# In the past loop SyncE asks for the rows of the tile two on ahead of a tile's turn

## The chip, the cores and the metric

The kernel runs on all 8 cores of one Trainium2 chip. The time is the device time of the slowest core, in microseconds (us). Before the change it is 413.9 us, the median of three runs (412.03 to 417.0). One execution was profiled, of 415.35 us; its slowest core, core 7, spans 413.6 us from its first to its last instruction. All rows are of core 7 where no other core is named.

## The reference

One layer of a streaming encoder over 4096 frames of width 1024. The rows are normalised and projected by one matrix whose columns feed three groups of heads. The first group, gated linear attention, carries a state over the whole sequence, in chunks of 64 frames; a frame reads the state at the end of its own chunk.

```python
h = rms_norm(x, g_norm[l])
proj = h @ w_in[l]
(gq, gk, gv, gz, g_lr, sq, sk, sv, sz, xq, xz) = jnp.split(proj, split_idx, axis=-1)
log_a = jax.nn.log_sigmoid((g_lr @ w_a2[l] + b_a[l])) / GLA_TAU
...
u = jnp.einsum('bnshk,bnshv->bnhkv', k_dec, v)
def step(state, xs):
    g_c, u_c = xs
    return g_c[..., None] * state + u_c, state
```

The second group is sliding-window attention with sinks, the third cross-attention into 256 memory tokens. Each is gated; one output projection, the residual and a last normalisation close the block.

## The kernel before

Each core owns 512 of the 4096 frames, in four tiles of 128, and computes them alone. What it needs of the frames ahead of its own is their part in the linear attention's state. It takes that from the 15 nearest tiles of 128 past rows (`NEAR = 15`); farther ones are looked at only if the decay has not closed by then. This stretch, **the past loop**, runs from about 38 to 154 us. For past tile i:

- **The load** (`past_load(i)`, the DMA of L485): SyncE brings the rows, 512 KB, from HBM into one of two rooms `x_p` (named `gates` in the profile). The room is free once tile i - 2 has been squared by ScalarE (`q["ss"]`) and split by VectorE (`q["xlo"]`).
- ScalarE squares the rows (L857), VectorE makes the mean (`past_mean`, L1337), GpSimd the scale (L673), ScalarE the high half in 16 bits (`past_high`, L872), VectorE the low half (`past_low`, L1345, which raises `q["xlo"]`).
- **The turn** (`past_turn(i)`, L503): SyncE issues a DMA transpose of both halves, 512 KB, into one of two rooms `xT_p` (`hT_hi` and `hT_lo` in the profile). It waits for `ps`, the products of tile i - 2, and for both halves of tile i.
- TensorE multiplies the turned rows by keys and low rank (`past_project`, `w_pk` in the profile, 24 matmuls, into `proj` or `turn`); VectorE takes the low-rank part out (`past_low_rank`, L1355); TensorE turns it (L2071), and makes the decay's argument from it (`z`, matmuls `proj<-wa,lrT`); ScalarE takes logarithm and exponential, VectorE the decayed keys (`past_kdec`), and TensorE adds the tile into the state's sums (`past_sum`).

On VectorE the instructions of one pass stand in a fixed order: in pass i, `past_low_rank(i + 1)` stands behind `past_mean(i + 3)` of the pass before; so a load that is late for its square holds up a low-rank part that has nothing to do with it. On TensorE pass i holds `past_project(i + 2)` between the sums of tile i - 1 and `past_cum(i + 1)`. All is written out by hand, and the queues run in the order of the code.

Beside all this the weights of the core's own seven projection groups come in: **the quarters** (`raw_quarters`, L475), 512 KB each, one or two for a tile behind its load, 18 of them from tile 2 on (and one load of `x_in` at tile 2). ScalarE takes their magnitudes (L835) and both ScalarE and VectorE split them in halves, in places between the steps of the past tiles. All of these DMAs are issued from SyncE and stand in its one queue.

Of the kernel before, what the change touches and what calls it, by code (L numbers as in the profile page):

```python
# [125 lines left out]
def build_kernel(nc, x, mem, pos, constants_in, w_groups, w_a2_b, w_mem, w_out, g_final, x_past, x_past_t,  # L126
                 mem_t, w_past, out):
    ctx = ExitStack()
    with ctx:
# [306 lines left out]
        def split_through(eng, g):  # L436

            eng.wait_ge(s["w_lo_s"], KD * (g + 1))
# [28 lines left out]
        def _(sp):  # L467
# [3 lines left out]
            def raw_quarters(g, begin, end):  # L471

                n = KD * GCOLS[g] // 4
                for j in range(begin, end):
                    sp.dma_start(raw_rooms[RAW[g][0]][:, j * n:(j + 1) * n], w_groups[g][:, j * n:(j + 1) * n])\  # L475
                        .then_inc(w_raw_in[RAW[g][0]], 16)

            def past_load(i):

                b, q = i % 2, past  # L480

                if i >= 2:
                    sp.wait_ge(q["ss"], i - 1)
                    sp.wait_ge(q["xlo"], i - 1)
                sp.dma_start(x_p[b], x_past[i]).then_inc(x_past_in[b], 16)  # L485
# [5 lines left out]
            def past_turn(i):  # L491

                b, q = xT_buf(i), past
                if i > NEAR:
                    sp.wait_ge(q["ps"], i)
                elif i == NEAR:
                    sp.wait_ge(s["x_hi_s"], 1)
                    sp.wait_ge(s["x_lo_s"], 1)
                else:
                    sp.wait_ge(q["ps"], i - 1)  # L500
                sp.wait_ge(q["xhi"], i + 1)
                sp.wait_ge(q["xlo"], i + 1)
                sp.dma_start(xT_halves[b].rearrange("p a k r -> p (a k) r"), x_split[split_buf(i)].rearrange("p a d -> p (a d)"),  # L503
                             transpose=True).then_inc(xT_past_in[b], 16)
# [19 lines left out]
            raw_quarters(SQ, 1, 2)  # L524

            for i in range(2, NEAR):
                past_turn(i)
                if i + 2 < NEAR:
                    past_load(i + 2)
                if i == 2:  # L530
                    sp.wait_ge(s["halo"], HALO_PS)
                    sp.dma_start(x_in[:, 0, :], x[0:P, :]).then_inc(x_in_s[0], 16)
                    raw_quarters(SQ, 2, 3)
                if i == 3:
                    raw_quarters(SQ, 3, 4)
                if i == 4:
                    raw_quarters(GQK, 0, 2)
                if i == 5:
                    raw_quarters(GQK, 2, 3)
                if i == 6:  # L540
                    raw_quarters(GQK, 3, 4)
                if i == 7:
                    raw_quarters(GZ, 0, 1)
                if i == 8:
                    split_through(sp, KVL)
                    raw_quarters(XQZ, 0, 2)
                if i == 9:
                    raw_quarters(XQZ, 2, 4)
                if i == 10:
                    raw_quarters(GZ, 1, 2)  # L550
                if i == 11:
                    split_through(sp, SQ)
                    raw_quarters(GV, 0, 2)
                if i == 12:
                    raw_quarters(GV, 2, 4)
                if i >= 13:
                    raw_quarters(GZ, i - 11, i - 10)
# [1922 lines left out]
```

## Time and profile before

| what | value |
|---|---|
| median of 3 runs | 413.9 us |
| the profiled execution | 415.35 us |
| span of its slowest core | 413.6 us |
| spans of all cores | 406.3 to 413.6 us |
| TensorE busy | 372.8 us, 90% |
| VectorE busy | 273.5 us, 66% |
| ScalarE busy | 210.3 us, 51% |
| 16 DMA engines, queue q1 | 51.03 MB, 44.0% of the span |

The page cuts the span in 40 slices of 10.3 us. Its DMA row reads 7995899989899550 in the first sixteen: the DMA engines are busy for most of the time up to 134 us, and then only now and then. The granted TensorE clock is in the highest tenth in all of them. A time in brackets behind an instruction is how long its engine sat idle ahead of it, and the name behind it is what ended that.

### The profile page before, as it was taken

The numbers are of one execution on the slowest core, as the hardware profiler recorded it, in microseconds if no ns is written. First come the engines' busy times: TensorE is split into PE (matmuls) and PEld (weight loads), VectorE is DVE, ScalarE is ACT, GpSimd is POOL, SyncE is SP. The second block draws the span as 40 slices with busy tenths as digits, with TensorE's granted clock in tenths as the row PEclk, the third lists the DMA queues.
The fourth block names the chain that finished last, engine by engine and source line by source line (L and its number), as shares of the span: only waits on it lengthen the run. The fifth ranks groups of instructions, "written<-read, shape, count | busy, mean of one in ns | idle before, by whom it ended". The sixth has DMA issues, their size and how long they took to land.

```text
span 413.6 us, 7222 instructions; the slowest of 8 cores (406.3 to 413.6 us)
## 1 busy us (share of the span) xinstructions
PE 372.8 (90%) x2613; PEld 234.0 (57%) x2613; DVE 273.5 (66%) x687; ACT 210.3 (51%) x375; POOL 47.4 (11%) x114
## 2 busy tenths in 40 slices
PE   0898688899787979999999999999999999998993
PEld 0686565677565756574545566455654555455541
DVE  4689258699696796569537635673558378985532
ACT  3175468697775679472258553632252573532210
POOL 4020040020010000020020102010110110022000
PEclk9999999999999899999999999999999999999999
DMA  7995899989899550304023410000067021001102
GB/s 166 324 336 207 200 208 213 249 207 250 267 242 219 139 199 8 108 0 154 0 103 104 126 78 2 0 2 2 1 230 280 0 103 51 2 0 52 52 8 95
DMA packets 37306, 51.54 MB, mean 125 GB/s; under 512 B 28417, under 2 KB 28434, under 8 KB 35602
## 3 DMA queue, kind: packets, MB, share of 16 engines
q1 hardware_dynamic: 37266, 51.03, 44.0%
q8 instruction: 23, 0.38, 0.4%
q14 instruction: 17, 0.14, 0.1%
HBM read 42.11 MB, written 2.10 MB: 107 GB/s over the span
## 4 chain that ended last, share of the span: by engine, by line
PE 64%; issue 15%; DVE 6%; DMA 4%; ACT 1%; POOL 1%; SPq 1%; DVEq 0%; POOLq 0%; ACTq 0%
PE proj L1963 46%; PE score L1963 6%; DMA scratch<-w_group 4%; PE decay_ps L1963 3%; PE turn L1963 2%; PE kv_ps L1963 2%; PE turn L1972 1%; PE score L2205 1%; PE turn L2360 1%; DVE W L1268 1%; POOL small L673 1%; PE turn L2382 1%; DVE w_pk L1396 1%; DVE W L1725 0%; PE turn L2271 0%
## 5 line engine op out<-in xcount | busy, mean ns | idle before, releaser
L1963 PE MATMUL proj<-W,hT_hi 128*128 128x512 f16 (+1 forms) x448 | 125.7, 365 | 0.0
L1963 PE MATMUL proj<-W,hT_lo 128*128 128x512 f16 (+1 forms) x224 | 81.7, 365 | 0.0
L1963 PEld LDWEIGHTS proj<-W,hT_hi 128*128 128x128 f16 x448 | 42.4, 98 | 44.3 <-issue 2.8
L1963 PEld LDWEIGHTS proj<-W,hT_lo 128*128 128x128 f16 x224 | 21.9, 98 | 23.3
L1963 PE MATMUL proj<-w_pk,hT_hi 128*128 128x272 f16 (+1 forms) x163 | 25.2, 311 | 10.4 <-DVE w_pk L1481 10.4
L1963 PEld LDWEIGHTS proj<-w_pk,hT_hi 128*128 128x128 f16 (+1 forms) x163 | 19.2, 119 | 14.4 <-issue 10.3
L1963 PE MATMUL proj<-W 128*128 128x512 f16 x120 | 26.6, 379 | 0.0
L1268 DVE SCALAR_TENSOR_TENSOR W<-scratch,small,W 128x512 f16<-128x512 f32 (+1 forms) x40 | 26.4, 688 | 0.0
L857 ACT ACTIVATE tanh_z<-gates 128x1024 f16<-128x1024 f32 x15 | 15.8, 1051 | 16.6 <-DMA gates<-x_past 16.6
L1431 DVE SCALAR_TENSOR_TENSOR gates<-tanh_z,proj 128x512 f32<-128x512 f32 (+1 forms) x12 | 7.2, 598 | 25.5 <-ACT tanh_z L927 25.5
L673 POOL TENSOR_TENSOR small<-small 128x1 f32<-128x1 f32 x15 | 12.6, 841 | 96.9 <-DVE small L1337 96.9
L835 ACT ACTIVATE W<-scratch,small 128x1365 f32<-128x1365 f32 (+5 forms) x15 | 19.8, 1321 | 6.7 <-DMA scratch<-w_group 6.4
L927 ACT ACTIVATE tanh_z<-proj,small 128x512 f32<-128x512 f32 (+1 forms) x12 | 7.4, 617 | 30.7 <-PE proj L1963 30.6
L1963 PE MATMUL turn<-w_pk,hT_lo 128*128 128x272 f16 (+1 forms) x142 | 20.8, 301 | 0.0
L1963 PEld LDWEIGHTS proj<-W 128*128 128x128 f16 x120 | 11.5, 98 | 13.8 <-issue 0.6
L1049 ACT ACTIVATE x_halves<-W 128x512 f16<-128x512 f32 x8 | 5.0, 627 | 25.6 <-DVE W L1710 19.9
L1963 PE MATMUL proj<-W,w_pk 128*128 128x512 f32 x40 | 17.9, 597 | 0.0
L1963 PEld LDWEIGHTS turn<-w_pk,hT_lo 128*128 128x128 f16 (+1 forms) x142 | 15.7, 111 | 3.7 <-issue 0.3
L848 ACT ACTIVATE W<-scratch,small 128x512 f16<-128x512 f32 (+1 forms) x25 | 15.5, 669 | 2.8 <-DVE small L1246 2.8
L1963 PE MATMUL score<-W 128*128 128x256 f32 x64 | 14.4, 381 | 0.8 <-DVE memT_k L1329 0.8
L1963 PE MATMUL score<-gqk,W 128*128 128x256 f16 x108 | 14.2, 273 | 0.9 <-issue 0.9
L1963 PE MATMUL proj<-wa,lrT 17*128 17x256 f32 x30 | 10.3, 423 | 5.0 <-DVE la_rows L1383 5.0
(347 smaller groups left out, 761.0 us busy)
## 6 DMA issues: line engine op xcount, KB each, us to landing
gates<-x_past SPq DMA_DIRECT2D x15, 512.0 KB, 4.8
scratch<-w_group SPq DMA_DIRECT2D x12, 512.0 KB, 7.0
w_pk<-w_out SPq DMA_DIRECT2D x5, 1024.0 KB, 5.0
W<-w_group SPq DMA_DIRECT2D x8, 512.0 KB, 5.1
W<-w_out SPq DMA_DIRECT2D x2, 2048.0 KB, 8.2
W<-w_mem SPq DMA_DIRECT2D x2, 1024.0 KB, 20.5
x_in<-x SPq DMA_DIRECT2D x4, 512.0 KB, 4.9
scratch<-w_group SPq DMA_DIRECT2D x1, 2048.0 KB, 8.9
```

The source lines that it names most:

```text
L673: g.tensor_tensor(p_rs[:, col], p_ms[:, col], minus_half[:, 0:1], ALU.pow).then_inc(q["rs"], 1)
L835: a.activation(junk, raw_rooms[RAW[g][0]][:, begin:end], ACT.Abs, scale=g_top, accum_out=w_parts[:, g, part:part + 1]).then_inc(s["w_sum_s ...
L848: a.activation(w_hi(g)[:, k, :], raw(g)[:, k, :], ACT.Copy, scale=block_scale(g, k))\
L857: a.activation(square_junk, x_p[i % 2], ACT.Square, accum_out=p_ss[:, col]).then_inc(q["ss"], 1)
L927: a.activation(tanh_z[:, 0:width], ps[:, cols], ACT.Tanh, scale=unscale_half[:, g:g + 1])\
L1049: a.activation(y_junk[:, cols], y[t][:, cols], ACT.Square, scale=D ** -0.5, accum_out=y_ss[:, 2 * t + h:2 * t + h + 1]).then_inc(s["y_ss"], 1)
L1268: v.scalar_tensor_tensor(out=w_lo(g)[:, k, :], in0=raw(g)[:, k, :], scalar=block_scale(g, k), in1=w_hi(g)[:, k, :], op0=ALU.mult, op1=ALU. ...
L1396: v.scalar_tensor_tensor(out=halves[:, 1, :], in0=w_pk[:, k, :], scalar=past_w_scale, in1=halves[:, 0, :], op0=ALU.mult, op1=ALU.subtract) ...
L1431: v.scalar_tensor_tensor(out=gates[:, n.p, at:at + width], in0=tanh_z[:, 0:width], scalar=1.0, in1=ps[:, cols], op0=ALU.add, op1=ALU.mult) ...
L1963: return t_.matmul(o, lhsT=l, rhs=r, start=first, stop=last)
L1972: i = t_.transpose(bk[:].bitcast(F16)[:, cols], half[:, cols], ident16[:])
L2205: i = t_.transpose(mixT_banks[k // 4][:, (k % 4) * P:(k % 4 + 1) * P], mix[:, k * P:(k + 1) * P], ident[:])
```

## The change

In the loop over past tiles on SyncE the two calls change places. For tile i, `past_load(i + 2)` stood behind `past_turn(i)`, and now stands ahead of it. The rest of the pass, the weights' quarters and the load of `x_in`, follows the turn as before. The waits within the two functions are the same as before, and for the last two tiles, which have no load, nothing changes.

```diff
             for i in range(2, NEAR):
-                past_turn(i)
                 if i + 2 < NEAR:
                     past_load(i + 2)
+                past_turn(i)
                 if i == 2:
                     sp.wait_ge(s["halo"], HALO_PS)
                     sp.dma_start(x_in[:, 0, :], x[0:P, :]).then_inc(x_in_s[0], 16)
```

On PE, DVE, ACT and POOL no instruction moves. On SyncE, at the loop's start, the queue read before (L485 is a load of past rows, L503 a turn, L532 the load of `x_in`, L475 a quarter):

```order
L503 DMA_TRANSPOSE hT_hi<-W 128x16x128
L485 DMA gates<-x_past 128x1024
L532 DMA x_in<-x 128x1024
L475 DMA scratch<-w_group 128x1024
L503 DMA_TRANSPOSE hT_lo<-W 128x16x128
L485 DMA gates<-x_past 128x1024
L475 DMA scratch<-w_group 128x1024
L503 DMA_TRANSPOSE hT_hi<-W 128x16x128
L485 DMA gates<-x_past 128x1024
L475 DMA W<-w_group 128x1024 x2
L503 DMA_TRANSPOSE hT_lo<-x_in 128x16x128
```

and at the same place it now reads:

```order
L485 DMA gates<-x_past 128x1024
L503 DMA_TRANSPOSE hT_hi<-W 128x16x128
L532 DMA x_in<-x 128x1024
L475 DMA scratch<-w_group 128x1024
L485 DMA gates<-x_past 128x1024
L503 DMA_TRANSPOSE hT_lo<-W 128x16x128
L475 DMA scratch<-w_group 128x1024
L485 DMA gates<-x_past 128x1024
L503 DMA_TRANSPOSE hT_hi<-W 128x16x128
L475 DMA W<-w_group 128x1024 x2
L485 DMA gates<-x_past 128x1024
```

Each turn has one load more ahead of it, each load one turn less, and a quarter has the same DMAs ahead of it as before.

## Rows read from the trace of the kernel before

**Rows 1.** The page: its first line, and the busy row of PE.

```profile
span 413.6 us, 7222 instructions; the slowest of 8 cores (406.3 to 413.6 us)
PE 372.8 (90%) x2613; PEld 234.0 (57%) x2613; DVE 273.5 (66%) x687; ACT 210.3 (51%) x375; POOL 47.4 (11%) x114
```

**Rows 2.** Spans and granted clock by core.

```profile
core 2: 406.3 us, clock 0.993
```

**Rows 3.** L1972, turns of own tiles, cores 2 and 7: ns min/median/max, first and last start.

```profile
L1972 PE MATMUL turn<-ident,x_halves x64: 219/219/314, 146.3 to 264.2; 128*128 128x128 f16 x64
...
L1972 PE MATMUL turn<-ident,x_halves x64: 219/219/229, 154.3 to 271.4; 128*128 128x128 f16 x64
```

**Rows 4.** Waits, 38 to 156 us: engine, line, waited for; us in total, times, longest.

```profile
ACT tanh_z L857 <- DMA gates<-x_past: 13.7, 6, 4.5
...
PE turn L2071 <- DVE p_lr L1355: 7.1, 7, 1.7
ACT W L835 <- DMA scratch<-w_group: 6.4, 3, 4.0
PE proj L1963 <- DVE la_rows L1383: 5.0, 3, 2.7
```

**Rows 5.** Timeline of PE: start, us, instruction, idle before it and what ended that.

```profile
46.03 0.52 PE L1963 MATMUL proj<-gv,hT_hi 128*128 128x272 f16 x3 [1.77 <-DMA hT_hi<-W]
...
51.90 0.28 PE L2071 MATMUL turn<-ident,p_lr 128*16 128x128 f32 x1 [1.72 <-DVE p_lr L1355]
...
55.24 0.52 PE L1963 MATMUL turn<-gv,hT_lo 128*128 128x272 f16 x3 [0.37 <-DMA hT_lo<-W]
...
60.33 0.28 PE L2071 MATMUL turn<-ident,p_lr 128*16 128x128 f32 x1 [1.04 <-DVE p_lr L1355]
...
72.30 0.52 PE L1963 MATMUL turn<-gv,hT_lo 128*128 128x272 f16 x3 [1.29 <-DMA hT_lo<-x_in]
...
78.06 0.28 PE L2071 MATMUL turn<-ident,p_lr 128*16 128x128 f32 x1 [1.62 <-DVE p_lr L1355]
...
87.58 0.51 PE L1963 MATMUL turn<-gv,hT_lo 128*128 128x272 f16 x3
...
101.18 0.51 PE L1963 MATMUL turn<-gv,hT_lo 128*128 128x272 f16 x3
...
106.36 0.28 PE L2071 MATMUL turn<-ident,p_lr 128*16 128x128 f32 x1 [0.92 <-DVE p_lr L1355]
...
134.71 0.67 PE L1963 MATMUL proj<-wa,lrT 17*128 17x256 f32 x2 [2.71 <-DVE la_rows L1383]
```

**Rows 6.** Timeline of ACT, the square behind its load.

```profile
50.31 1.06 ACT L857 ACTIVATE tanh_z<-gates 128x1024 f16<-128x1024 f32 x1 [4.48 <-DMA gates<-x_past]
```

**Rows 7.** Timeline of SyncE's queue: start, us that the issue took.

```profile
41.27 2.27 SPq L503 DMA_TRANSPOSE hT_hi<-W  x1
43.64 0.81 SPq L485 DMA_DIRECT2D gates<-x_past  x1
...
44.98 0.42 SPq L475 DMA_DIRECT2D scratch<-w_group  x1
45.51 7.15 SPq L503 DMA_TRANSPOSE hT_lo<-W  x1
...
94.83 3.15 SPq L503 DMA_TRANSPOSE hT_lo<-W  x1
```

**Rows 8.** L503, the turn issued at 81.4 us: issue to landing.

```profile
L503 SPq DMA_TRANSPOSE hT_lo<-W x1: 2142/2142/2142, 81.4 to 81.4; - x1
...
DMA to landing us min/median/max: 4.3/4.3/4.3
```

**Rows 9.** L503, the turn issued at 45.5 us.

```profile
DMA to landing us min/median/max: 9.7/9.7/9.7
```

**Rows 10.** L485, the load issued at 107.1 us.

```profile
DMA to landing us min/median/max: 4.0/4.0/4.0
```

**Rows 11.** L475, the quarter issued at 45.0 us.

```profile
DMA to landing us min/median/max: 7.8/7.8/7.8
```

**Rows 12.** L503, the turn issued at 94.8 us.

```profile
DMA to landing us min/median/max: 6.0/6.0/6.0
```

**Rows 13.** Windows: busy us of PE, PEld, DVE, ACT, POOL, then granted clock, DMA share, GB/s.

```profile
64.00:72.00 8.00, 6.76 (x53) 4.93 (x50) 6.45 (x17) 7.10 (x13) 0.74 (x1) 1.00 1.17 231
...
80.00:90.00 10.00, 10.00 (x82) 7.95 (x81) 9.62 (x24) 9.25 (x17) 1.14 (x2) 1.00 0.83 230
...
135.50:139.00 3.50, 3.50 (x18) 2.31 (x17) 3.36 (x7) 3.33 (x7) 0.00 (x0) 0.52 0.27 60
```

## The prediction

> **What bounds the kernel now.** I began with the page and the spans by core. The reader is to see that TensorE is busy for 90% of the span, so what it idles is what can be won [rows 1], and that the cores differ: 406.3 to 413.6 us [rows 1, 2]. The next view says where they differ. On core 2 the first turn of an own tile, the end of the past loop, starts at 146.3 us, on core 7 at 154.3 us [rows 3]. What follows lasts 406.3 - 146.3 = 260.0 us on the one and 413.6 - 154.3 = 259.3 us on the other. So a microsecond won or lost in the past loop passes to the end whole, and only the loop matters here, from about 38 to 154 us.
>
> Then the waits in the loop. ScalarE waits 13.7 us for loads of past rows and 6.4 us for quarters; TensorE waits 7.1 us for `p_lr` and 5.0 us for `la_rows` [rows 4]. These hang together: a late load delays the square, that delays `past_mean`, and `past_low_rank` of another tile stands behind it. At 50.31 us ScalarE starts the square after 4.48 us of idling for the load [rows 6], and at 51.90 us TensorE has idled 1.72 us for `p_lr` [rows 5]. The `la_rows` waits come from the quarters instead, through a decay that stands behind a magnitude on ScalarE; the largest is 2.71 us at 134.71 us [rows 5].
>
> TensorE also waits for turns: 1.77, 0.37 and 1.29 us at 46.03, 55.24 and 72.30 us [rows 5]. So both the load and the turn are late in this loop, and the change takes from one to give to the other.
>
> Last the queue. A turn issued into a quiet queue holds SyncE for 2.14 us and lands after 4.3 us [rows 8]. One behind a load, `x_in` and a quarter holds it for 7.15 us and lands after 9.7 us [rows 7, 9]. The load stands behind that issue. The DMA share is about 1 in a stretch with two quarters to a tile and 0.83 in one with one [rows 13]: the queue is backlogged in parts of the loop and has a little room in others.
>
> **The change, term by term (core 7).**
>
> *What the load gains.* It waits for the same two semaphores, which the turn waited for too, and it no longer stands behind the turn's issue: 2.1 us [rows 8] to 7.15 us [rows 7] earlier at the issue, and one transposed tile fewer ahead of it in the queue. The squares waited at most 4.5 us [rows 4]. I take all of TensorE's idling that late loads cause as gone: 1.72 + 1.04 + 1.62 + 0.92 = 5.3 us [rows 5], less what the terms below swallow. The rest of the 7.1 us [rows 4] I leave, since there a quarter holds ScalarE. From below this could be 0, if the turn's lateness fills the same gaps.
>
> *What the turn loses.* Three DMAs issued in a row at 43.64, 44.50 and 44.98 us: the last landed at 44.98 + 7.8 = 52.8 us [rows 7, 11], and the turn behind it at 45.51 + 9.7 = 55.2 us [rows 7, 9]. The square behind the first of the three started at 50.31 us [rows 6], so a copy of 512 KB costs (52.8 - 50.3) / 2 = 1.25 us in a full queue, and a turn 2.4 us. In a quiet queue a load lands 4.0 us after its issue [rows 10]; a turn behind it lands at 4.0 + 2.4 = 6.4 us in place of 4.3 us [rows 8], 2.1 us later. So each turn is 1.25 us (full queue) to 2.1 us (quiet queue) later. Where turn 2 starts a backlog 2.1 us later, the next turns inherit it until the queue has run dry. For the backlogged ones I take 1.8 us, nearer the quiet end, because the backlog from 41 to 78 us starts with a quiet queue.
>
> *How much room a turn has.* The turn of 81.4 us lands at 81.4 + 4.3 = 85.7 us, and TensorE takes it at 87.58 us without idling: 1.9 us of room [rows 5, 8]. The turn of 94.83 us lands at 100.8 us and is taken at 101.18 us: 0.4 us [rows 5, 7, 12]. The three that TensorE idles for have none.
>
> *The sum, along TensorE*, positive where it is behind its old time:
> - Turn 2 (46.03 us): 2.1 us later, then the 1.72 us for `p_lr` fall away. Turn 3 swallows both, as TensorE waits for it anyway: its products start 1.8 us later.
> - The `p_lr` wait of 1.04 us goes: +0.8 us. Turn 4 adds nothing at this lateness.
> - Turn 5 (72.30 us) is fixed by the queue: +1.8 us. The wait of 1.62 us goes: +0.2 us.
> - The two turns after that with 1.9 us of room against 2.1 us of delay: +0.2 us each, +0.6 us.
> - The turn taken at 101.18 us: its 1.8 us less the room of 0.4 us, 1.4 us, makes +2.0 us. The wait of 0.92 us goes, +1.1 us, and the `la_rows` wait behind it hangs on a quarter, which keeps its place in the queue, so it swallows some of the rest. I take half: +0.5 us.
> - The wait of 2.71 us at 134.71 us hangs on a quarter too. It could swallow all that is left; I leave the 0.5 us, for the quarter's issue now stands behind a longer turn.
>
> The sum is +0.5 us on the profiled execution's 415.35 us: 415.9 us. That execution stands 1.45 us above the median of the runs, so the forecast is 413.9 + 0.5 = **414.4 us**. Bounds of the terms: the gaps of 5.3 us all won and no turn late, -5.3 us; all turn delays paid and none swallowed, worked out in rival C.
>
> *Edits with no cost of their own.* No instruction is added. A load's issue takes 0.81 us of SyncE [rows 7] now ahead of the turn; it is within the quiet-queue delay above (the load's 4.0 us count from its issue). If the queue is full the turn's issue would stand anyway.
>
> *The clock.* Behind the idling of 2.71 us at 134.71 us the granted clock is 0.52 from 135.5 to 139 us, the level of 1.2 GHz, against 1.00 before [rows 13]; at half speed 3.5 us of matmuls cost up to 1.7 us. The new order makes TensorE's gap ahead of turn 2 1.77 + 2.1 = 3.9 us, so such a stretch at 46 to 50 us is likely. I cost it at nothing, since turn 3 comes only at 57 us and TensorE would wait for it; if turn 3 is earlier, it is 1.7 us.
>
> *What the Trainium skill would say.* "DMA: Bandwidth & Descriptors", section "Queues, rings and completion order", says that each DMA engine takes the descriptors of one issuing queue in ring order. By that rule every turn stands behind the whole of its load wherever it is issued; the sum would get rival C's term at each tile. The rows of 45.51 us, a turn that took 9.7 us behind three copies, agree.
>
> By "Advanced Engine Details and Errata", section "X-Bar Transpose (TRN2)", a transposing DMA is as fast as a plain one. The trace has 2.4 us for the turn against 1.25 us for a copy of the same bytes. By the rule a load would gain about 1.2 us less of queue from going ahead, and nothing in the sum would change sign.
>
> **The rivals.**
>
> B, *the turns hide.* If other cores' reads are what slows the copies, the turn's 1.8 us may fall within its room at every tile, and all late loads are mended. For it: the largest single waits in the loop are for loads, and 1.9 us of room exist in the steady part. Against: three turns have no room at all. Time: 413.9 - 5.3 = 408.6 us.
>
> C, *the turn becomes the bound* (the slower side). Place: TensorE ahead of each tile's products. Price: 1.8 us more at turns 3 and 5 and 2.1 us at turn 2, 1.4 us at the turn of 101.18 us, 0.2 us at each of two, and none swallowed: 7.5 us. Two stretches of lower clock at 1.7 us make 10.9 us, less the 5.3 us of loads: +5.6 us, 419.5 us. It decides where the turn's delay passes the room, so above 1.9 us in the steady part. For it: the ring order and backlog. Against: the queue fixes when turns 3 and 5 land, so their delays do not add up.
>
> D, *nothing changes at the slowest core*: in the new order another core ends last, or the quarters' waits at 109 and 134 us fix the end. Time: 413.9 us, within 0.3%.
>
> That the change doesn't do what it says is excluded: the order of SyncE's queue shows it, and both functions keep their waits.
>
> **Numbers.** Chances: forecast A 0.40, B 0.20, C 0.25, D 0.15. A and D are both within 1%, which is about what a measurement of this kernel tells from no change, and I put 0.01 of B there. Faster by over 1% (under 409.8 us): 0.19. Within 1%: 0.56. Slower by over 1% (over 418.0 us): 0.25. The range leaves out the outer part of B and of C: 408.0 to 419.5 us. A and D alone would hold 411 to 417 us.
>
> **What would show it.** ScalarE's wait for loads falls from 13.7 us to under 4 us; if not, the load's term is wrong. The turns of L503 hold SyncE for 4 us or more at nearly all tiles, in place of 2.1 us in the quiet ones, and land 6 us or more after their issue. TensorE's idle time for `hT_hi` and `hT_lo` rises from 3.4 us to 7 us or more, and that for `p_lr` falls to under 3 us. Turn 2 lands 1.5 to 2.1 us later than at 46.0 us. If the turns of the steady part land within 5 us, B is right; if idling for turns is above 10 us, C is. The first L1972 start of the slowest core tells the sum directly: 154.3 us before, 154.8 us by my sum. The forecast fails if the stretch behind the loop isn't 259 to 261 us, or if the queue's backlog clears at another tile than taken here.

## The result, and the profile after

The changed kernel takes 420.68 us (median of 5 runs, 415.84 to 423.98) against 413.9 us (411.97 to 420.71): slower by a ratio of 1.0143, 95% interval 1.0082 to 1.0204. The ratio is taken from the executions in the faster of two states that the chip's cores show, three of the five after; the two medians alone would give 1.0164. The forecast was 414.4 us, with 419.5 us as the upper end of the range. The time is above that end.

The profiled execution of the changed kernel took 418.55 us. First its page, and the spans by core, beside [rows 1, 2]:

```profile
span 416.8 us, 7222 instructions; the slowest of 8 cores (407.7 to 416.8 us)
PE 377.9 (91%) x2613; PEld 238.0 (57%) x2613; DVE 273.7 (66%) x687; ACT 210.8 (51%) x375; POOL 47.0 (11%) x114
PEclk9999899798999988999999999999999999999998
```

```profile
core 1: 416.8 us, clock 0.970
...
core 4: 407.7 us, clock 0.990
```

The matmuls are the same 2613, yet TensorE is busy 5.1 us longer than in [rows 1]. That is no added work: the clock row now has 7 and 8 in five of its first sixteen slices. Before, the same row had an 8 in one of the sixteen, where the text above says none:

```profile
PEclk9999999999999899999999999999999999999999
```

Spans and clock go together: the core at 0.990 ends 9 us ahead of the one at 0.970.

The end of the loop on core 1, for [rows 3] (L1972, ns min/median/max, first and last start):

```profile
L1972 PE MATMUL turn<-ident,x_halves x64: 219/219/314, 155.4 to 274.6; 128*128 128x128 f16 x64
```

What follows lasts 416.8 - 155.4 = 261.4 us, and 260.0 us in the mean of the 8 cores (260.2 before). The loop ends at 152.8 us in the mean of the cores, 150.2 before. So in the mean the loss lies in the loop, as the gain would have. Core 7, on which the forecast was worked out, is not the slowest now, and its loop ends half a microsecond later than before (154.3 us):

```profile
L1972 PE MATMUL turn<-ident,x_halves x64: 219/219/229, 154.8 to 271.6; 128*128 128x128 f16 x64
```

The waits of core 1, 38 to 156 us, for [rows 4]:

```profile
PE proj L1963 <- DMA hT_hi<-W: 6.6, 2, 3.7
PE turn L1963 <- DMA hT_lo<-x_in: 4.0, 1, 4.0
ACT W L835 <- DMA scratch<-w_group: 3.8, 2, 3.6
PE proj L1963 <- DVE la_rows L1383: 2.0, 1, 2.0
ACT tanh_z L857 <- DMA gates<-x_past: 1.4, 1, 1.4
PE turn L2071 <- DVE p_lr L1355: 1.0, 2, 0.9
```

From core 7 before to core 1 after, the load waits of ScalarE went from 13.7 to 1.4 us, and with them TensorE's for `p_lr`, from 7.1 to 1.0 us. TensorE waits for turns instead, 10.5 us in three waits. These are the three, in the timeline of TensorE (start, us, instruction, idle before it), for [rows 5]:

```profile
47.84 0.86 PE L1963 MATMUL proj<-gv,hT_hi 128*128 128x272 f16 x3 [3.72 <-DMA hT_hi<-W]
...
73.78 0.86 PE L1963 MATMUL turn<-gv,hT_lo 128*128 128x272 f16 x3 [3.95 <-DMA hT_lo<-x_in]
...
99.12 0.86 PE L1963 MATMUL proj<-gv,hT_hi 128*128 128x272 f16 x3 [2.86 <-DMA hT_hi<-W]
```

These three matmuls took 0.86 us each time, in place of 0.52 us in [rows 5]. The windows ahead of and behind the waits say why (start and end, length, busy us of PE, PEld, DVE, ACT, POOL, then granted clock, DMA share, GB/s), for [rows 13]:

```profile
43.90:47.50 3.60, 0.22 (x2) 0.00 (x0) 0.63 (x2) 2.76 (x6) 0.00 (x0) 1.00 0.86 225
47.50:50.90 3.40, 3.06 (x13) 2.20 (x14) 0.00 (x0) 0.00 (x0) 0.00 (x0) 0.50 0.96 258
71.40:78.20 6.80, 4.42 (x20) 3.07 (x21) 1.69 (x9) 1.56 (x3) 0.74 (x1) 0.50 1.08 236
98.70:102.10 3.40, 2.98 (x14) 2.09 (x15) 0.35 (x1) 0.12 (x1) 0.76 (x1) 0.50 1.06 347
```

In the first TensorE idles at 1.00. In the next it works at 0.50, the level of 1.2 GHz. The clock also stands at 0.50 from within the second and the third wait on.

Last SyncE's queue (start, us that the issue took), for [rows 7]:

```profile
41.13 0.33 SPq L485 DMA_DIRECT2D gates<-x_past  x1
41.56 3.58 SPq L503 DMA_TRANSPOSE hT_hi<-W  x1
...
45.80 0.42 SPq L475 DMA_DIRECT2D scratch<-w_group  x1
46.32 0.37 SPq L485 DMA_DIRECT2D gates<-x_past  x1
46.80 6.58 SPq L503 DMA_TRANSPOSE hT_lo<-W  x1
...
63.72 7.85 SPq L503 DMA_TRANSPOSE hT_lo<-x_in  x1
...
83.65 3.55 SPq L503 DMA_TRANSPOSE hT_lo<-W  x1
...
90.36 4.71 SPq L503 DMA_TRANSPOSE hT_hi<-W  x1
...
97.09 5.84 SPq L503 DMA_TRANSPOSE hT_lo<-W  x1
```

The landing of the turn issued at 41.56 us, with one load ahead of it:

```profile
DMA to landing us min/median/max: 6.2/6.2/6.2
```

No turn of a tile with a load is now issued in the 2.1 us of a quiet queue [rows 8].

The same, as means over the 8 cores, from the two traces (us):

| in the loop | before | after |
|---|---|---|
| TensorE idle for turns | 3.4 | 8.4 |
| TensorE idle for `p_lr` | 5.0 | 1.2 |
| TensorE idle for `la_rows` | 3.2 | 2.7 |
| clock at the 1.2 GHz level | 3.9 | 10.7 |
| ScalarE waits for loads | 11.8 | 0.2 |
| ScalarE waits for quarters | 5.1 | 8.3 |
| SyncE in the issues of turns | 47.1 | 58.6 |
| end of the loop | 150.2 | 152.8 |

In this pair of traces the idle rows nearly cancel: +5.0 - 3.8 - 0.5 = +0.7 us. The other 1.9 us of the loop's +2.6 us are longer matmuls. Tile by tile the products of tiles 2 to 14 start against their old time at +1.8, +1.4, +0.1, +0.6, +0.5, +0.5, +1.1, +2.5, +1.9, +1.7, +2.1, +2.4 and +2.6 us. So here tiles 2 and 3 are late, tiles 4 to 7 about even, and tiles 8 and 9 lose what stays lost.

One reserve, and a large one. The mean span of the 8 cores is 410.4 us in the profiled execution before and 412.8 us in that after, but 413.6 us over all five runs after, and 407.6 to 408.1 us for the kernel before on the three chips used below. The pair of traces shows 2.4 us of a loss that is about 6 us, and the execution before is the one that stands off. The experiments show where it lost time that others of the same order did not.

### The profile page after: what moved, and what is told of

It is laid out like the page before. It is cut to its first block, busy times and chain, and to the rows that moved or that the text cites. A ratio compares the mean times of both kernels' runs of the same rounds, so it can differ in the third digit from the quotient of the medians.

```text
span 416.8 us, 7222 instructions; the slowest of 8 cores (407.7 to 416.8 us)
## 1 busy us (share of the span) xinstructions
PE 377.9 (91%) x2613; PEld 238.0 (57%) x2613; DVE 273.7 (66%) x687; ACT 210.8 (51%) x375; POOL 47.0 (11%) x114
## 4 chain that ended last, share of the span: by engine, by line
PE 69%; DVE 9%; DMA 8%; issue 6%; SPq 1%; ACT 1%; DVEq 0%; POOLq 0%; POOL 0%; ACTq 0%
PE proj L1963 48%; PE score L1963 7%; DMA hT_hi<-W 4%; PE turn L1963 3%; PE decay_ps L1963 3%; DMA hT_lo<-x_in 2%; PE kv_ps L1963 2%; DMA scratch<-w_group 2%; DVE W L1268 1%; PE turn L1972 1%; DVE w_pk L1396 1%; PE score L2205 1%; PE turn L2360 1%; PE turn L2382 1%; DVE W L1345 1%
## 5 line engine op out<-in xcount | busy, mean ns | idle before, releaser
L1963 PE MATMUL proj<-w_pk,hT_hi 128*128 128x272 f16 (+1 forms) x163 | 27.5, 329 | 11.0 <-DVE w_pk L1481 11.0
L1963 PEld LDWEIGHTS proj<-w_pk,hT_hi 128*128 128x128 f16 (+1 forms) x163 | 20.3, 125 | 16.2 <-issue 10.9
L673 POOL TENSOR_TENSOR small<-small 128x1 f32<-128x1 f32 x15 | 13.3, 887 | 100.3 <-DVE small L1337 100.3
L1963 PE MATMUL turn<-w_pk,hT_lo 128*128 128x272 f16 (+1 forms) x142 | 21.7, 309 | 0.0
L1963 PEld LDWEIGHTS proj<-W 128*128 128x128 f16 x120 | 11.5, 98 | 13.8 <-issue 0.6
L900 ACT ACTIVATE decay<-proj 128x256 f32<-128x256 f32 x15 | 5.7, 382 | 22.1 <-PE proj L1963 22.0
L1963 PE MATMUL score<-gqk,W 128*128 128x256 f16 x108 | 15.4, 289 | 0.7 <-issue 0.7
```

What stands on the lines that cost most here:

```text
L673: g.tensor_tensor(p_rs[:, col], p_ms[:, col], minus_half[:, 0:1], ALU.pow).then_inc(q["rs"], 1)
L900: a.activation(decay[:], cum_ps, ACT.Exp).then_inc(q["dec"], 1)
L1963: return t_.matmul(o, lhsT=l, rhs=r, start=first, stop=last)
```

## Experiments

On two of these three chips (12 and 9) pairs of cores were throttled all through the loop in most runs, with the kernel before as well: their granted clock is 0.81 there, as on core 4 of the kernel first_at_2 below:

```profile
80.00:90.00 10.00, 10.00 (x68) 7.42 (x67) 8.11 (x20) 7.49 (x13) 1.98 (x2) 0.81 0.87 199
```

Medians of these chips say little. So I compare the mean span of the cores whose mean granted clock is above 0.95, with its standard error, to the kernel before on the same chip: 407.7 ± 0.3 (chip 12), 407.6 ± 0.5 (chip 9), 408.1 ± 0.3 us (chip 15). The cores at 0.81 serve as a second test. In the profiled executions they stand at 0.50 for less of the loop: 0.3 us in the mean of four in warm_before, and 3.7 us in the mean of four with the full change. So what the change costs them is not free of falls, but has fewer. Of them I take those with a mean granted clock of 0.90 to 0.95 and a span below 430 us.

**TensorE kept busy ahead of turn 2 (warm_after, warm_before).** If the fall behind the first gap is the loss, filling that gap with matmuls whose result is not used brings it back. The same is done to the kernel before with 12 in place of 24.

```diff
+FILL = {2: 24}
...
-                pe.wait_ge(xT_past_in[xT_buf(i)], xT_landed(i))
...
                 wait(pe, q["lr"], i - 1)
+                if i in FILL:
+                    pe.wait_ge(s["wpk_s"], 3 * KD)
+                    for _ in range(FILL[i]):
+                        mm(past_ps(i), ident16[:], w_pk_halves(1)[:, 0, :], True, True)
+                pe.wait_ge(xT_past_in[xT_buf(i)], xT_landed(i))
```

> The changed order, and on TensorE 24 matmuls of no use (128x272, f16) ahead of its wait for turn 2, about 2.8 us in the gap of 3.3 to 4.2 us that the change made there. Theory 1 (the traded idle times are about even and the loss is the granted clock, which falls behind the long gap at turn 2): the stretch at the level of 1.2 GHz from 46 to 55 us is gone on most cores, the loop's end is 1 to 2 us earlier than the changed kernel's mean of 152.8 us, the ratio to before is 1.000 to 1.010. Theory 2 (the turns' landing alone sets the loop): turn 3 lands when it did, the loop's end stays at 152.8 us, ratio 1.014 as with the change.

> The kernel before, and 12 matmuls of no use (128x272, f16, about 1.4 us) ahead of TensorE's wait for turn 2, in its gap of 1.4 to 2.0 us. The control for the fill: ratio 1.000 +- 0.005 by theory 1, as the clock fell behind that gap on one core of eight only; theory 2 the same. If it is faster by over 0.5%, the fill helps on its own and the other run must be read against this one.

Measured: warm_after 417.5 ± 0.5 us, ratio 1.0117 (1.0011 to 1.0223). It gives nothing back: the changed kernel without the fill spans 413.9 us by the same measure, on chip 9 (after_again, below). The fill itself worked. TensorE of core 1, and windows of the same core:

```profile
48.01 0.52 PE L1964 MATMUL proj<-gv,hT_hi 128*128 128x272 f16 x3 [0.91 <-DMA hT_hi<-W]
...
57.37 0.51 PE L1964 MATMUL turn<-gv,hT_lo 128*128 128x272 f16 x3 [2.41 <-DMA hT_lo<-W]
```

```profile
47.00:51.00 4.00, 3.09 (x26) 2.52 (x26) 0.75 (x4) 0.38 (x1) 0.00 (x0) 1.00 0.78 177
...
58.40:61.80 3.40, 3.40 (x18) 2.33 (x16) 0.00 (x0) 1.19 (x1) 0.00 (x0) 0.51 1.02 279
```

At 48 us the matmuls are fast again, at 0.52 us and a clock of 1.00. But TensorE then reaches turn 3 sooner and waits there 2.41 us, and the clock falls at 58.4 us. On this core time won at turn 2 is waited for at the next late turn. The run alone doesn't clear the clock, though. Turn 3 landed at 56.2 us in the mean of the four cores at full clock, 1.3 us later than in the trace of the changed kernel, which neither theory foresaw, and their loops ended at 153.6 us. The ratio is nearer to theory 2's 1.014 than to theory 1's range. And the extra matmuls have a price that I can't separate out: warm_before gives 409.6 ± 0.4 us, 1.9 us over its partner by spans, and a ratio of 1.0016 (0.9973 to 1.0059). Why it costs that is open.

**The new order at some tiles only.** At tile 2 alone (first_at_2, and again on the other chip as first_at_2b), from tile 3 on, to tile 6, and from tile 7 on. Only the condition differs: `i == 2`, `i > 2`, `i <= 6`, `i > 6`.

```diff
             for i in range(2, NEAR):
-                if i + 2 < NEAR:
+                load_first = i == 2
+                if load_first and i + 2 < NEAR:
                     past_load(i + 2)
                 past_turn(i)
+                if not load_first and i + 2 < NEAR:
+                    past_load(i + 2)
```

> The load ahead of the turn at tile 2 alone, the other tiles as before. Theory 1: turn 2 is 2 us late and TensorE's gap there is 3.3 to 4.2 us, so the clock falls on most cores at 46 to 51 us; the later tiles are as before but for a queue that is 2 us behind, so most of the loss is here: ratio 1.006 to 1.014. Theory 3 (each of the turns pays its part, the tile does not matter): one tile of eleven, ratio 1.000 to 1.004.

> The load ahead of the turn from tile 3 on, tile 2 as before. Theory 1: turn 2 lands at 46.0 us as before and the clock stays high at 46 to 55 us; the late loads are still mended, so the ratio is 0.995 to 1.005. Theory 3: ten tiles of eleven pay, ratio 1.010 to 1.016.

> The changed kernel itself, on the chip of the next three runs. Its first result was a ratio of 1.014 (1.008 to 1.020), with the loop's end at 152.8 us in the mean over the cores against 150.2 us before. All theories: 1.008 to 1.020 again, and the loss appears between the products of tiles 8 and 10 (93 to 102 us).

> The load ahead of the turn at tiles 2 to 6 only. In the traces the products of tile 7 start 0.5 us later with the change than before, in the mean over the cores, those of tile 9 2.5 us later. Theory 4 (the early tiles trade evenly; the loss is made from tile 7 on, where no load was late and the turns and the quarters come 1.5 to 2 us later): ratio 0.997 to 1.004. Theory 1 (the long gap ahead of turn 2 and the clock behind it): ratio 1.006 or more, since that gap is still there.

> The load ahead of the turn at tile 2 alone, again. In the first look at it the third turn landed at 52.9 us, against 54.8 us before, as one copy fewer stood between turns 2 and 3, and the loop ended early on the two cores that could be compared. If that holds: ratio 0.985 to 0.998, loop's end 1 to 3 us ahead of the kernel before on this chip. Theory 1: 1.005 or more.

> The load ahead of the turn at tiles 7 to 12 only. Theory 4: nothing is won, since ScalarE waited for few of these loads, and turns and quarters are 1.5 to 2 us later: ratio 1.005 to 1.012, loop's end 2 us or more behind the kernel before. Theory 1: turn 2 as before, ratio 0.998 to 1.003.

Measured, each to the kernel before on its chip:

| order changed at | chip | mean span, us | more than before | cores at 0.81, more | mean granted clock |
|---|---|---|---|---|---|
| nowhere (before) | 12 / 9 | 407.7 / 407.6 | | | 0.987 / 0.989 |
| tile 2 | 12 | 408.3 ± 0.8 | +0.7 | -0.3 | 0.984 |
| tile 2, again | 9 | 408.8 ± 0.7 | +1.1 | +0.8 | 0.983 |
| tiles 3 to 12 | 12 | 415.3 ± 0.4 | +7.6 | +3.5 | 0.978 |
| tiles 2 to 6 | 9 | 412.2 ± 0.7 | +4.5 | +2.5 | 0.981 |
| tiles 7 to 12 | 9 | 410.4 ± 0.5 | +2.8 | +0.9 (+2.1 with one core of 435.2 us) | 0.985 |
| all (after_again) | 9 | 413.9 ± 0.7 | +6.3 | +3.1 | 0.980 |

(after_again rests on four executions, eight cores at 0.81 among them.)

Against the expectations: tile 2 alone costs 0.2 to 0.3%, as theory 3 had it (each turn pays its part) and not theory 1; the gain of 0.2 to 1.5% expected of its second run did not come. From tile 3 on it is 1.9%, above even theory 3's 1.6%. Tiles 2 to 6 cost 1.1%, so the early tiles don't trade evenly, against theory 4. Tiles 7 to 12 cost 0.7%, within theory 4's 0.5 to 1.2%. The full change costs 1.5%, as expected.

So the loss has no single place: tile 2 costs about 0.9 us, tiles 3 to 6 some 3.6 us (4.5 - 0.9), tiles 7 to 12 2.8 us. That sums to 7.3 us against 6.3 ± 0.9 us for all together. The shares are rough, as the stretches are not independent: where the new order begins at tile 3 or 7, that turn has two loads ahead of it since the turn before, and where it ends behind tile 2 or 6 the next has none. The 7.6 us from tile 3 on, more than for all, may come of that; no run tests it.

The early tiles' share is what the first pair of traces hid. These are the profiled executions up to the products of tile 7, the cores below full clock left out (us, means of the cores):

| order up to tile 6 | execution | cores | products of tile 7 start | TensorE idle since 38 us | of it for turns | for `p_lr` | at 0.50 |
|---|---|---|---|---|---|---|---|
| old | before | 8 | 86.1 | 7.0 | 3.4 | 3.2 | 1.3 |
| old | first_from_7 | 6 | 82.9 | 4.6 | 2.3 | 1.4 | 0.0 |
| new | after | 8 | 86.6 | 6.1 | 6.1 | 0.0 | 6.4 |
| new | after_again | 4 | 86.1 | 6.4 | 6.4 | 0.0 | 5.1 |
| new | first_to_6 | 6 | 88.4 | 7.8 | 7.7 | 0.0 | 6.8 |

(In first_from_7 turn 7 already stands behind its load.) The execution before had more to win than this other one of the same order. On chip 9, where the last two of the new order ran as well, they reach tile 7 later than first_from_7 by 3.2 and 5.5 us. They idle 1.8 and 3.2 us more up to there, and have 5.1 and 6.8 us more at 0.50. So the loss is both, idling and clock, and the +0.7 us of idling belongs to one pair of executions.

How much is the clock's? The mean granted clock of the cores at full clock is 0.9887 before and 0.9801 after on chip 9, which is 2 x 0.0086 x 408 = 7 us more at the lower level, worth at most 3.5 us of matmuls. So up to about half of the loss can be the clock. That is worked out, not shown: no run takes all the falls away and leaves the rest. The cores at 0.81 lose 3.1 ± 1.0 us, but can't be read as the change without the clock, since they had nothing to win: in warm_before they idle 0.1 us for `p_lr`, where the mean of the cores before was 5.0 us.

The fall behind turn 2 by itself costs little. In first_at_2 it is missing. Core 0, whose span is 401.8 us:

```profile
46.69 0.52 PE L1966 MATMUL proj<-gv,hT_hi 128*128 128x272 f16 x3 [3.61 <-DMA hT_hi<-W]
```

In first_at_2b it came on five of the six cores at full clock, within 46 to 58 us. Core 6, whose span is still only 406.7 us:

```profile
47.61 0.86 PE L1966 MATMUL proj<-gv,hT_hi 128*128 128x272 f16 x3 [4.12 <-DMA hT_hi<-W]
```

The two kernels are one, at +0.7 and +1.1 us. As load 5 then stays behind turn 3, that turn lands at 53.5 us in the mean of the cores, in place of 54.8 us in the trace of before.

**The loads in another queue (act_load).** The load leaves SyncE's queue: ScalarE issues it, two or three steps ahead of the square. If each turn is late because the queue is served in order (R), its delay must vanish. If loads and turns share what moves them (E), it stays.

```diff
-                if i + 2 < NEAR:
-                    past_load(i + 2)
                 past_turn(i)
...
+            def act_load(i):
+
+                act.wait_ge(past["ss"], i - 1)
+                act.wait_ge(past["xlo"], i - 1)
+                a.dma_start(x_p[i % 2], x_past[i]).then_inc(x_past_in[i % 2], 16)
...
+                if i + 5 < NEAR:
+                    act_load(i + 5)
                 if i + 4 < NEAR:
                     past_square(i + 4)
```

> The loads of past tiles 4 to 14 issued from ScalarE, in its own queue, at once when the low half of two tiles before is done; the turn and the quarters stay on SyncE, and no load stands ahead of a turn there. Theory R (what costs is the load's 0.5 MB ahead of the turn in the one queue): the turns land after 4.3 to 5.5 us, the loads are as early as with the change, ratio 0.985 to 1.000. Theory E (the sixteen DMA engines are what is shared, whichever queue a copy stands in): the turns land 1 to 2 us later than in the kernel before although no load is ahead of them, ratio 1.005 to 1.02.

Measured: 416.3 ± 0.5 us, ratio 1.0217 (1.0114 to 1.032), the slowest of all and just above what E allowed. SyncE's queue on core 0, where nothing was issued in the 7.5 us ahead of the turn, its landing, and what TensorE pays:

```profile
40.83 3.79 SPq L503 DMA_TRANSPOSE hT_hi<-W  x1
44.68 0.57 SPq L530 DMA_DIRECT2D x_in<-x  x1
```

```profile
DMA to landing us min/median/max: 7.8/7.8/7.8
```

```profile
48.70 0.59 PE L1971 MATMUL proj<-gv,hT_hi 128*128 128x272 f16 x3 [4.88 <-DMA hT_hi<-W]
```

Over the 8 cores turn 2 takes 8.6 us from issue to landing here, 6.2 us with the load ahead of it in its own queue, 4.6 us with the load behind it. It lands 3.7 us later than before, where E expected 1 to 2 us. The comparison is not of one load with one: ScalarE issued two, load 4 together with the turn and load 5 3.3 us behind it:

```profile
40.84 0.38 ACTq L861 DMA_DIRECT2D gates<-x_past  x1
...
44.16 0.34 ACTq L861 DMA_DIRECT2D gates<-x_past  x1
```

The packets tell the two apart. The turn's first packet starts 3.3 us after its issue, against 2.6 us behind the load in its own queue and 1.3 us before, and its last ends after 5.7, 4.9 and 3.9 us. Load 5 can only have stretched what comes behind: the landing follows the last packet by 2.9 us here, by 1.2 and 0.7 us there. SyncE is held for 3.79 us though no load stands in its queue. So a turn is delayed by a load in flight beside it also where the two stand in different queues: R falls and E stands in kind, with two loads as the likely reason for the size. The Trainium skill, "DMA: Bandwidth & Descriptors", section "Queues, rings and completion order", says that a DMA engine takes turns between the queues it has work for, a packet at a time. By that a second queue shares the engines and doesn't keep a load out of the turn's way; the 3.3 us to the first packet agree.

**Half the bytes (half_after, half_before).** The loads of past tiles 4 to 14 bring half of their columns, in either order.

```diff
+                if 4 <= i < NEAR:
+                    sp.dma_start(x_p[b][:, 0:D // 2], x_past[i][:, 0:D // 2]).then_inc(x_past_in[b], 16)
+                    return
                 sp.dma_start(x_p[b], x_past[i]).then_inc(x_past_in[b], 16)
```

> The order of before, with the loads of tiles 4 to 14 cut to their first 512 columns, 256 KB (the other columns keep the rows of two tiles before, so the state is not the reference's). It is the base of the next run. Fewer bytes in the queue: 1 to 3 us faster than before by both theories.

> The changed order, loads of tiles 4 to 14 cut to 256 KB in the same way. If the load's transfer ahead of the turn is what costs, half the bytes cost half: this kernel's cores with a mean granted clock above 0.95 span 2 to 4 us more than those of the run with the order of before and the same loads, where the full loads made 6.3 us (413.9 against 407.6). If it is the order on SyncE and the fixed part of a load, they span 5 to 7 us more.

Measured: half_before 404.1 ± 0.4 us, 4.0 us below its partner where 1 to 3 us were expected, ratio 0.9897 (0.9836 to 0.9958); half_after 407.0 ± 0.4 us, ratio 0.9984 (0.9928 to 1.004). With half the bytes the new order costs 3.0 ± 0.5 us, half of the 6.3 us that it costs with all (on chip 9). Turn 2 lands 1.0 us later than in half_before in the mean (46.3 to 45.2 us), against 1.8 us with whole loads. So the cost goes with the bytes that pass ahead of the turn, and not with the order alone, which was to cost 5 to 7 us. The waits of core 0, half_after first, then half_before:

```profile
PE proj L1966 <- DMA hT_hi<-W: 2.7, 1, 2.7
```

```profile
PE turn L2074 <- DVE p_lr L1358: 2.7, 3, 1.4
...
PE proj L1966 <- DMA hT_hi<-W: 1.6, 1, 1.6
```

None of these kernels beats the one before with all of its work done. The loads issued from GpSimd's queue were not tried.

## Why the prediction was wrong

Held:

- *What the load gains.* ScalarE's load wait fell to 0.2 us in the mean (under 4 was forecast), TensorE's for `p_lr` to 1.2 us (under 3).
- *What a turn loses.* Turn 2 takes 1.6 us longer and lands 1.8 us later in the mean, within 1.5 to 2.1 us. The ten behind it land 0.2 to 3.6 us later than before, the last three of them 3.2, 3.0 and 3.6 us, which has the lateness of the loop in it.
- *Idling for turns* was to be 7 us or more: 8.4 us in the mean. On the slowest core it is 10.5 us, and above 10 us was the sign for rival C.
- *The place*: the loop. The stretch behind it was 260.0 us in the mean, within 259 to 261, though 261.4 us on the slowest core.

Failed:

1. **Turns 3 and 5 "swallow" and are "fixed by the queue", and behind tile 9 the rest is swallowed again.** The forecast was 0.6 us behind at tile 7 and 0.5 us at the end. The pair of traces has +0.5 us at tile 7 too, but the partial kernels show that as chance: the new order at tiles 2 to 6 alone costs 4.5 ± 0.9 us, at tiles 7 to 12 2.8 us. From tile 7 to tile 9 the traces go from +0.5 to +2.5 us, as the sum had it for the turn of 101.18 us (+2.0 us), and none of it is swallowed behind that: +2.6 us at tile 14. Turn 3 itself was no fixed point. It landed at 55.0 us in the mean, 0.2 us later than before and not 1.8 us, and 1.3 us later than the 53.7 us of first_from_7, whose order is the old one there.
2. **The clock, costed at nothing.** For the one fall that it foresaw, at 46 to 50 us, that was nearly right: the order changed at tile 2 alone costs about 0.9 us, with the fall (first_at_2b) or without. But the reason was not. TensorE, at half speed, came to tile 3's products at 56.2 us, behind turn 3's landing at 55.0 us: what bound there was the slow matmuls. And one place was counted where the falls come wherever a turn is long waited for: 10.7 us at the lower level in the mean against 3.9 us. That is at most 3.4 us of matmuls, 1.9 us by the traces' own sum.
3. **The gain of 5.3 us, taken from one core with much to win.** In the mean of the 8 cores the `p_lr` waits fell by 3.8 us. Core 7, the slowest before, is the one that idled most, 18.0 us in the loop against 14.1 us in the mean. On that core the sum came out to the tenth, a loop's end at 154.8 us, and that was luck: its waits for turns rose from 3.5 to 9.8 us, those for `p_lr` fell from 7.1 to 1.4 us and those for `la_rows` from 5.0 to 2.1 us, and its stay at 1.2 GHz rose from 3.4 to 10.2 us. In the mean the 8 cores won 3.8 us where core 7 won 5.7 us, and the loops of five of them ended 3.8 to 6.6 us later.
4. **"The quarter keeps its place in the queue", so the waits for `la_rows` swallow the rest.** It keeps its place in the order but not in time. SyncE sits in each turn's issue until the copies ahead have landed: at the twelve turns of core 1 with a load, the issue ends 0.1 to 0.4 us before the last of them. That is 11.5 us more of SyncE in sum, and the quarter's issue stands behind it. The quarters of tile 9 are issued at 100.3 and not 98.1 us, and the later of them lands at 107.0 and not 105.2 us; ScalarE waits 8.3 us for quarters, not 5.1, and the `la_rows` waits gave back only 0.5 us. The prediction named the longer issue in one sentence and left 0.5 us for it. That the late quarters are what kept the waits up is argued from the traces; no run separates it.
5. **The chances.** Rival C, at 419.5 us, had the mechanism and nearly the time: turns paid in full, two stretches of low clock, none swallowed. It got 0.25, on the argument that the queue fixes turns 3 and 5. The partial kernels say that turns are paid for all through the loop (0.9, 3.6 and 2.8 us), which is that rival's rule. Its +5.6 us is close to the 6 us lost, and its two stretches at the lower level are what the traces have, 6.7 us more in the mean. Its split into 7.5 us of turns and 5.3 us of loads no run confirms.

The Trainium skill, "DMA: Bandwidth & Descriptors", section "Queues, rings and completion order", has the ring order by which the prediction gave rival C's term at each tile, and so the better sum. Ring order is not the one thing at work, as act_load showed: there the load stood in another ring, and the turn's first packet was no earlier.

So the step that failed is the swallowing, with the clock beside it: lateness of turns was taken to vanish in waits that were there anyway, in gaps read on one core of one execution. On the cores shown, ten waits for turns and `p_lr` of at most 1.8 us became five, three of them of 2.9 to 4.0 us, with the clock at 0.50 around each. How the loss of about 6 us divides between idling and clock stays open within the bound above.

## What to carry to other kernels

In a DMA queue in which everything is used, letting one transfer go first moves a wait and doesn't remove it. Compare what the waiting costs on either side: here several short waits of TensorE became a few long gaps ahead of its matmuls, and those were paid twice, once as idling and once as matmuls at a granted clock of 0.50 (1.2 GHz). Work out the gain on more than the slowest core of one execution: here that core idled most of all, and the same order in another execution idled 2.4 us less up to tile 7. When an issue holds its engine until what is ahead has landed, what stands behind it in program order is late too, though its place in the order is unchanged. And moving the load to another engine's queue gave the turn no room of its own here.

## What the runs showed of the hardware

- Turn 2 landed 8.6 us after its issue beside two loads from another queue, 6.2 us behind one load in the same queue, 4.6 us with none ahead. Its last packet ended after 5.7, 4.9 and 3.9 us.
- The issue of a transposing DMA held SyncE for 2.1 us in a quiet queue and 3.2 to 7.9 us with copies in flight (core 1 of the changed kernel), 3.79 us with the copy in another queue.
- Cores at a granted clock of 0.81 all through the loop spanned 420.0 ± 0.2 us, 12.4 us more than the others (407.7 us). On them TensorE hardly waits: in first_at_2 it idles 3.2 to 5.0 us in the loop, against 14.1 us in the mean before. In the same execution cores 0 and 1 stood at 1.00 and cores 2 to 7 at 0.81.
- A gap of 3.72 us was followed by the lower clock on one core, one of 3.61 us on a core of another kernel was not, and in warm_after one of 2.41 us was.
